# Cached-key scores of the sample rows moved under the key and value products, with the queries as weights

## What was changed

The query pair and query products come first behind the ConvFFN, the key and value products after them, with the second normalisation pass (buffers `tb[1]` and `mu`) between. When the queries are there, DVE spreads the sample rows' queries to `qd` and to `qdn`, where each sequence has 32 columns with zeros outside its 8 query columns, and gives the first handoff. PE waits for it behind the key/value pair. `cached_keys` takes `qdn` (128 x 32) as weights and the cached keys as moving operand, 512 columns at a time, and gathers the sequences of a column group in banks 6 and 7; three units run ahead of each of the key/value products 2 to 6 and behind that of c = 6. The key units have buffers of their own (`kb`, three). In branches 1 and 2 every token's scores against all four tokens' rows are computed, and DVE keeps the right ones by four masked sums. The scores lie with queries on partitions: the copies and transposes of `s_sb` and `sn_sb` go. Keys are reloaded in six pieces, with the bias tables between; `scores` waits for all six. SP's order of value units changes, and the sample exponential of ACT comes ahead of `exps(0)`.

```diff
-        ("ffn0", (21, 21, 12, 12), 0), ("kv", (3, 3, 3, 3), 0), ("q", (2, 2, 1, 1), 0),
-        ("att", (9, 9, 9, 9), 1), ("wo", (2, 2, 2, 2), 0), ("ffn1", (21, 21, 12, 12), 0)):
+        ("ffn0", (21, 21, 12, 12), 0), ("q", (1, 1, 2, 2), 0), ("kv", (3, 3, 3, 3), 0),
+        ("att", (5, 5, 4, 4), 1), ("wo", (2, 2, 2, 2), 0), ("ffn1", (21, 21, 12, 12), 0)):
...
-N_ATT = 36
+N_CACHE = 18
+Q_SLOT = (0, 1, 2, 3, 2, 3)
...
-        kst = [at(f"kst{i}", [P, T], F, o_f + 8448 + 4224 * i) for i in range(2)]
+        ada_bufs = tmp + [at(f"ada{i}", [P, T], F, o_f + 8448 + 4224 * i) for i in range(2)]
+        kst = [at(f"kst{i}", [P, T], F, o_f + 25600 + 4224 * i) for i in range(2)]
...
+        kb = [at(f"kb{i}", [P, UNIT], F, o_e + 4096 * i) for i in range(3)]
...
+        qdn = at("qdn", [P, 6, NS, 32], F, o_t + 1536)
...
-        ada_bufs = tmp + kst
+        kv_bufs = [tb[1], mu]
...
+            for c in range(4):
+                fetch(e, "q", Q_SLOT[c], c, 0)
+            e.wait_ge(FF[0]["state"], 2 * NJ)
+            e.dma_start(outs["cfo"][0], ostate[:, :, :]).then_inc(cfo_out[0], 16)
+
+            def key_unit(i):
+                if i >= 3:
+                    e.wait_ge(key_done, i - 2)
+                e.dma_start(kb[i % 3][:, :], ins["att"][i]).then_inc(key_in[i % 3], 16)
+
+            e.wait_ge(turned, 28)
+            for i in range(3):
+                key_unit(i)
+            for c in (4, 5):
+                fetch(e, "q", Q_SLOT[c], c, 1)
+
             def kv_fetch(c):
                 fetch(e, "kv", c % 4, c, c // 4)
 
-            for c in range(8):
+            for c in range(4):
                 kv_fetch(c)
-            e.wait_ge(FF[0]["state"], 2 * NJ)
-            e.dma_start(outs["cfo"][0], ostate[:, :, :]).then_inc(cfo_out[0], 16)
             for c in range(6):
                 e.wait_ge(job_free[c % 2], JB["k"] + c // 2 + 1)
                 e.dma_start(outs["kt"][c], kst[c % 2][:, :]).then_inc(kst_out[c % 2], 16)
-                if c < 4:
-                    kv_fetch(8 + c)
+                kv_fetch(4 + c)
+                if c >= 1:
+                    for i in range(3 * c, 3 * c + 3):
+                        key_unit(i)
             for n in range(18):
                 c, part = n // 3, n % 3
                 e.wait_ge(v_free[n % 2], n // 2 + 1)
@@ -704,11 +725,8 @@
                                 vst[n % 4][:, :, :]).then_inc(vst_out[n % 4], 16)
                 else:
                     e.dma_start(outs["v"][TP:T, cs], vst[n % 4][0:TSAM, 0, :]).then_inc(vst_out[n % 4], 16)
-                if n == 8:
-                    for s in (A0, A1):
-                        fetch(e, "q", s, s, 0)
-            for c in range(2, 6):
-                fetch(e, "q", c % 4, c, c // 4)
+                if n in (2, 5):
+                    kv_fetch(10 + n // 3)
...
+            for s in range(4):
+                e.wait_ge(used[s], n_split("kv", s, 2) + 1)
             for b in range(2):
                 e.wait_ge(kst_out[b], 48)
+            e.wait_ge(v_done, 18)
+            load_bias(0)
+            for u in range(6):
+                c = 2 * (u % 3) + u // 3
+                e.dma_start(kt[:, c, :], outs["kt"][c]).then_inc(att_in[0], 16)
+                if 1 <= u < 4:
+                    load_bias(u)
             for b in range(4):
                 e.wait_ge(vst_out[b], 16 * (5 if b < 2 else 4))
-            e.dma_start(kt[:, :, :], outs["kt"].rearrange("c p t -> p c t")).then_inc(att_in[0], 16)
+            e.dma_start(bsam[:, :, :], ins["bias_s"]).then_inc(att_in[3], 16)
             v = outs["v"]
             e.dma_start(v_sb[0][:, :, :], v[0:TP, 0:256].rearrange("(b p) n -> p b n", p=P)).then_inc(att_in[1], 16)
             e.dma_start(vn[:, :], v[TP:T, :]).then_inc(att_in[2], 16)
-            e.dma_start(bsam[:, :, :], ins["bias_s"]).then_inc(att_in[3], 16)
-
-            def load_bias(n):
-                e.dma_start(btab[:, n % 4, :, :], ins["bias_p"][n]).then_inc(b_in[n % 4], 16)
-
             for n in range(4):
-                load_bias(n)
-
-            for n in range(4, 8):
                 att_unit(n)
             e.dma_start(v_sb[1][:, :, :].rearrange("p (r b) n -> p r b n", r=4),
                         v[0:TP, 256:512].rearrange("(b p r) n -> p r b n", b=2, r=4)).then_inc(att_in[4], 16)
             for r in range(2):
                 e.dma_start(v_sb[2][64 * r:64 * r + 64, :, :],
                             v[0:TP, 512:768].rearrange("(i b r) n -> r i b n", b=8, r=2)[r]).then_inc(att_in[5 + r], 16)
-            for n in range(8, 22):
+            for n in range(4, 8):
                 att_unit(n)
             for n in (4, 5):
                 e.wait_ge(at_["nm"], 4 * (n - 4) + 4)
                 load_bias(n)
-            for n in range(22, N_ATT):
+                if n == 4:
+                    for m in range(8, 11):
+                        att_unit(m)
+            for n in range(11, N_CACHE):
...
+            e.wait_ge(handoff, 3)
+            nc.scalar.activation(lsam[:, :, :], lsam[:, :, :], ACT.Exp, bias=cols[:, 1, 0:1], accum_out=cols[:, 2, 0:1]
+                                 ).then_inc(handoff, 1)
             exps(0)
             exps(1)
...
-            act_ada(e, 3, Q_SHKV, ada_bufs)
+            act_ada(e, 3, Q_SHM1, ada_bufs)
+            for c in range(6):
+                e.wait_ge(used[Q_SLOT[c]], n_split("q", Q_SLOT[c], c // 4) + 1)
+                act_branch(qt[:, c, :], c, c // 2, 0.125)
+            act_ada(e, 4, Q_SHKV, kv_bufs)
...
-            dve_gain(e, ch, P_NKV, Q_SCKV)
-            e.wait_ge(wide_sb, 5)
-            dve_ada(e, ch, 3, Q_SHKV, ada_bufs)
-            e.wait_ge(h_hi_done, 32)
             e.wait_ge(mod_done, 28)
             dve_gain(e, ch, P_NM1, Q_SCM1)
+            e.wait_ge(wide_sb, 5)
+            dve_ada(e, ch, 3, Q_SHM1, ada_bufs)
+            e.wait_ge(h_hi_done, 32)
+            dve_gain(e, ch, P_NKV, Q_SCKV)
             e.wait_ge(cfo_out[0], 16)
+            dve_ada(e, ch, 4, Q_SHKV, kv_bufs)
+            for b in range(2):
+                e.wait_ge(job_free[b], JB["q"] + 3)
+                e.wait_ge(h_ready[b], 20)
+            e.memset(qdn[:, :, :, :], 0.0)
+            ch(e.memset(qd[:, :, :, :], 0.0))
+            e.tensor_copy(qd[0:64, :, :, 0], qt[0:64, :, TP:T])
+            ch(e.tensor_copy(qd[64:P, :, :, 1], qt[64:P, :, TP:T]))
+            for n in range(NS):
+                last = e.tensor_copy(qdn[:, :, n, 8 * (n % 4):8 * (n % 4) + 8],
+                                     qd[:, :, TS_ * n:TS_ * n + TS_, :].rearrange("p c t h -> p c (t h)"))
+            last.then_inc(handoff, 1)
+            for g in (1, 2):
+                e.wait_ge(key_done, 8 * g)
+                for t in range(TS_):
+                    m, src, dst = ident[:, I_T + t:I_T + t + 1], bank[5 + g][:, P * t:P * t + P], lsam[:, g, 0:P]
+                    if t == 0:
+                        ch(e.tensor_scalar(dst, src, m, None, ALU.mult))
+                    elif t < TS_ - 1:
+                        ch(e.scalar_tensor_tensor(dst, src, m, dst, ALU.mult, ALU.add))
+                    else:
+                        e.scalar_tensor_tensor(dst, src, m, dst, ALU.mult, ALU.add).then_inc(key_read, 1)
+            e.wait_ge(key_done, N_CACHE)
+            e.tensor_copy(lsam[:, 0, 0:P], bank[6][:, 0:P]).then_inc(key_read, 1)
...
-            e.wait_ge(handoff, 1)
-
-            for n in range(18):
-                s, k = n % 4, n // 4
-                e.wait_ge(landed[s], 16 * (n_land("att", s, k) + 1))
-                for pr in range(2):
-                    if n < 16:
-                        g, q0 = 1 + n // 8, TS_ * (n % 8)
-                        for t in range(TS_):
-                            cc = ((2 * g + pr) * TSAM + q0 + t) * 2
-                            mm = e.matmul(bank[6][:, cc:cc + 2], w_raw[s][:, (pr * TS_ + t) * P:(pr * TS_ + t + 1) * P],
-                                          qd[:, 2 * g + pr, q0 + t, :], start=True, stop=True)
-                    else:
-                        for nn in range(4):
-                            q0 = TS_ * (4 * (n - 16) + nn)
-                            cc = (pr * TSAM + q0) * 2
-                            mm = e.matmul(bank[6][:, cc:cc + 8], w_raw[s][:, (nn * 2 + pr) * P:(nn * 2 + pr + 1) * P],
-                                          qd[:, pr, q0:q0 + TS_, :].rearrange("p t h -> p (t h)"), start=True, stop=True)
-                mm.then_inc(att_used[s], 1)
-            e.wait_ge(att_in[0], 16)
-            for c in range(6):
-                mm = e.matmul(bank[7][0:TSAM, 64 * c:64 * c + 64], kt[:, c, TP:T], qd[:, c, :, :].rearrange("p t h -> p (t h)"),
-                              start=True, stop=True)
-            mm.then_inc(handoff, 1)
...
+            def new_keys():
+                e.wait_ge(att_in[0], 96)
+                for c in range(6):
+                    g, r = c // 2, slice(64 * (c % 2), 64 * (c % 2) + 64)
```

(59 more changed lines are left out.)

69 lines of the change are left out of this document (25 added, 44 removed).

## What the kernel has to compute

```python
hkv = _rmsnorm(x, p['norm_kv']) * (1 + sc) + sh
kv = (hkv @ p['w_kv']).reshape(N, T, 2, N_HEADS, HEAD_DIM)
...
h = _rmsnorm(x, p['norm_mix'][l]) * (1 + sc_m) + sh_m
q = (h @ w_q).reshape(N, T, N_HEADS, HEAD_DIM)
...
# sample rows, per branch: 129 keys at distance m * dil, from cache and new keys
s = jnp.einsum('nthd,ntmhd->nhtm', q, kg) * (HEAD_DIM ** -0.5)
logits = jnp.where(valid, s + bias_g.T, NEG_INF)
```

## Where the time went without the edit

| | |
|---|---|
| median of 3 runs | 2782.06 us (2777.21 to 2784.82) |
| profiled execution | 2784.69 us, of it the span 2782.9 us |
| mean granted TensorE clock | 0.94 |
| PE / DVE / ACT / POOL busy | 2613.9 / 1283.0 / 962.8 / 920.5 us |
| HBM read / written | 236.27 / 58.67 MB |

### One profiled run, no edit

The page is one execution under the profiler, slowest core; times in us unless marked ns, Lnnn a source line. Parts: engine busy times, 40 slices in busy tenths (PEclk is TensorE's granted clock), DMA queues, the critical chain, the costliest instruction groups (busy, mean ns, idle before and its releaser), DMA issues.

```text
span 2782.9 us, 41068 instructions
## 1 busy us (share of the span) xinstructions
PE 2613.9 (94%) x16462; PEld 2477.8 (89%) x16462; DVE 1283.0 (46%) x1517; ACT 962.8 (35%) x2198; POOL 920.5 (33%) x483
## 2 busy tenths in 40 slices
PE   5899989999999999999899888979999999999996
PEld 3777769999999999999899886869999999999996
DVE  3778875554344444444620304465643333333335
ACT  3311214443333433334520302322533333333333
POOL 1322215253344443433251300013444443333330
PEclk8999989999999999999899966579999999999997
DMA  7477540033334444422021262210111111111101
GB/s 270 158 214 205 160 143 31 1 141 133 115 144 155 155 155 155 155 76 76 16 98 47 77 211 84 71 60 16 53 54 46 46 46 47 46 46 46 41 30 69
DMA packets 90316, 270.71 MB, mean 97 GB/s; under 512 B 27584, under 2 KB 37504, under 8 KB 88352
## 3 DMA queue, kind: packets, MB, share of 16 engines
q1 hardware_dynamic: 90144, 268.11, 28.3%
HBM read 236.27 MB, written 58.67 MB: 106 GB/s over the span
## 4 chain that ended last, share of the span: by engine, by line
PE 81%; DVE 5%; issue 4%; DMA 4%; SPq 2%; ACT 2%; POOL 2%; POOLq 0%; DVEq 0%; ACTq 0%
PE bank L267 48%; PE bank L1487 17%; PE bank L286 4%; DMA w_raw<-in_ws 1%; PE bank L1653 1%; PE bank L1555 1%; PE bank L1720 1%; DMA w_raw<-in_att 1%; POOL w_lo L253 1%; PE bank L385 1%; PE bank L372 1%; PE bank L1581 1%; SPq L653 1%; PE bank L1596 1%; PE bank L309 1%
## 5 line engine op out<-in xcount | busy, mean ns | idle before, releaser
L267 PE MATMUL bank<-h_hi,w_hi 128*128 128x352 f32 x2832 | 617.6, 326 | 14.5 <-issue 8.6
L267 PE MATMUL bank<-h_hi,w_lo 128*128 128x352 f32 x2832 | 611.6, 323 | 0.0
L267 PE MATMUL bank<-h_lo,w_hi 128*128 128x352 f32 x2832 | 610.8, 324 | 0.0
L253 POOL TENSOR_TENSOR w_lo<-w_raw,w_hi 128x1024 fp32r<-128x1024 f32 x182 | 483.8, 2660 | 132.0 <-ACT w_hi L1035 118.6
L267 PEld LDWEIGHTS bank<-h_hi,w_hi 128*128 128x128 f32 x2832 | 481.2, 189 | 37.5 <-issue 27.8
L1138 DVE SCALAR_TENSOR_TENSOR cv<-u,cwb,cv 128x1072 f32<-128x1072 f32 x88 | 155.2, 1763 | 752.2 <-ACT cv L906 752.2
L249 POOL CAST w_hi<-w_raw 128x1024 fp32r<-128x1024 f32 x168 | 203.9, 1214 | 867.0 <-DMA w_raw<-in_ws 327.5
L267 PEld LDWEIGHTS bank<-h_hi,w_lo 128*128 128x128 f32 x2832 | 487.4, 188 | 0.0
L267 PEld LDWEIGHTS bank<-h_lo,w_hi 128*128 128x128 f32 x2832 | 481.7, 188 | 0.0
L480 ACT ACTIVATE tb<-bank,mod 128x352 f32<-128x352 f32 x552 | 260.5, 543 | 253.0 <-PE bank L1487 173.4
L787 POOL TENSOR_TENSOR z_lo<-cv,z_hi 128x1024 fp32r<-128x1024 f32 x44 | 110.4, 2509 | 473.8 <-ACT z_hi L924 473.8
(11 more groups left out here) (228 smaller groups left out, 2840.9 us busy)
## 6 DMA issues: line engine op xcount, KB each, us to landing
w_raw<-in_ws SPq DMA_DIRECT2D x182, 512.0 KB, 5.3
w_mod<-in_wm SPq DMA_DIRECT2D x72, 512.0 KB, 6.0
out_kvs<-in_cache SPq DMA_DIRECT2D x8, 4088.0 KB, 19.9
w_modf<-in_wm SPq DMA_DIRECT2D x40, 512.0 KB, 4.2
w_raw<-in_att SPq DMA_DIRECT2D x36, 512.0 KB, 3.5
shifts<-full SPq DMA_DIRECT2D x128, 129.5 KB, 2.4
x<-in_xt SPq DMA_DIRECT2D x8, 1056.0 KB, 10.3
out_kvs<-in_cache SPq DMA_DIRECT2D x8, 1016.0 KB, 9.2
```

What stands on the lines that cost most here:

```text
L253: e.tensor_tensor(w_lo[s][:, :], w_raw[s][:, :], w_hi[s][:, :].bitcast(F), ALU.subtract).then_inc(split[s], 1)
L267: mm = e.matmul(bank[3 * b + c][:, 0:CW], w[s][:, kk * P:(kk + 1) * P], a[:, kk, c * CW:(c + 1) * CW], start=(kk == 0 and q == 0), stop=(k ...
```

## Measured

Change in run time: -1.7%.

The changed kernel takes 2732.18 us (median of four runs, 2728.12 to 2738.5) against 2779.64 for the kernel before on the same chip: a ratio of 0.983, interval 0.981 to 0.985. It is 47.5 us faster. The forecast, 2740 with a range of 2721 to 2765, was 7.8 us too slow. The profiled execution took 2735.29 us, 49.4 less than that of before.

The account below looks back on a forecast made before the run. PE, busy 94% of the span, was taken to bound the kernel. Earlier scores 28.8, less entry 0.4, plus stall 8.1 and clock 6, gave 42.5 us off 2784.7; less 2.6 for the median, 2740, range 2721 to 2765.

Parts of the forecast that it names:

- Queries first: Behind the ConvFFN: four query products take 46.87 us, then a gap of 3.8 to 4.0 and a pair of 25.4, ending at 1483.7.
- The handoff wait: After the key/value pair: PE waits 10 us (bounds 2 and 11) while DVE's query copies take turns with POOL's weight splitting.
- Memsets beside POOL: In the query spreading: memsets, scaled to about 1.4 us, taken as not held by POOL; if held, the wait is 11.
- Keys moving: Cached-key scores between products: 0.86 us a unit; 5.1 us for three units at 1.2 GHz, 14.6 for the other fifteen.
- column groups run in turn: Rival for the cached-key scores: a unit's two matmuls run one after the other, 16 x 0.86 us more, 2754; chance 0.08.
- Reload: Before the first prompt score: SP reaches the keys 5.8 us after the last product; six pieces and four bias loads take 13.8.
- pieces don't overlap: Rival for the key reload: six pieces and four bias loads take 28 us instead of 14, 2754; chance 0.05.
- Entry to the attention: At the attention's start: sample exponential ahead of the first prompt exponential delays DVE's first normalise; cost 0.4 us, bounds 0 and 2.
- The stall: Inside the attention: PE's 8.1 us wait for a value unit goes, since units 8 to 10 are issued between two bias waits.
- the stall only moves: Rival in the attention: SP still waits for a maximum ahead of the last seven units; 14 us back, 2754; chance 0.05.
- The clock: In the attention: without the stall, two steps take 4.6 us instead of 7.6, 6 us gained; bounds minus 15 and plus 18.
- the rival on the slower side: Between key/value products: key units come late and starve PE; one product late costs 58 us, 2798; chance 0.04.

Follow-up runs that it names:

- early_fetch: Changed kernel with weight units 4 to 7 of the key/value products issued ahead on SP, not behind the evacuation of the first jobs; 2734.61 us, ratio 0.983.
- after_units_behind: Changed kernel with value units 8 and on issued behind both bias waits, as in the kernel before; 2728.94 us, ratio 0.981.
- keys_together: Changed kernel with all 18 key units behind product 6 in one go, three loaded ahead; 2751.82 us, ratio 0.989.
- late_keys: Changed kernel with the six key groups, and the wait for the spread queries ahead of them, one product later; 2721.57 us, ratio 0.979.
- kt_first: Changed kernel with the first steps' scores waiting only for the first key piece, and bias tables 1 to 3 issued behind the values; 2721.56 us, ratio 0.979.
- alt_groups: Changed kernel with key units in alternating order, so that consecutive units lie in different pairs of column groups; 2730.44 us, ratio 0.981.

## Afterwards

### Why the prediction was right, point by point

- **Queries first.** Right: 46.86 us, then a gap of 3.64 and a pair of 25.2. P was 1485.2 where the forecast, with a first mark 2.0 us earlier, had 1483.7.
- **The handoff wait (forecast 10, bounds 2 and 11; measured 4.62).** The mechanism was right and the term was mis-sized, by 5.4 us. The step that failed is "POOL has four units to split": by the handoff two had been fetched and were split, the third came late, because SP's order put it behind a key write. I had read the queue of POOL but not SP's place in front of it. `early_fetch` gave the forecast's 10 (9.62) once the units were there.
- **Memsets beside POOL.** The memset of `qdn` took 1.34 us, as scaled, while a subtraction of POOL (1482.07 to 1485.37) was under way. The Trainium skill (SBUF — State Buffer, Who interferes with whom) exempts memsets on trn2; the trace agrees.
- **Keys moving (forecast 19.7; measured 16.8).** The forecast was 2.9 us too high. 0.86 us for the two matmuls of a unit is what the 2.70 us groups show (0.90), so the step from the earlier trace rows held; what I missed is that units of different column groups run beside each other too, which made two groups 1.85. The first group at 1.2 GHz took 5.27 up to the next product, forecast 5.1. The rival that column groups run in turn is refuted by the 2.70 and 1.85. The rule of the Trainium skill (TensorE: Matmul & The Clock Gate, The mechanism) that a load overlaps running matmuls only where the row group differs would have given about 8 us more; the trace doesn't agree: in the group at 1507.15 loads of 0.11 us start at 1507.62 and 1508.04 while matmuls run that use all 128 rows as well, and the whole group takes 1.85.
- **Products.** 124.1 us instead of 123.0: those next to key groups took 11.85 instead of 11.7.
- **Reload.** SP began 5.6 us behind the last product (forecast 5.8) and kt landed 12.9 us after the first issue (13.8). Right, and with it the rival that pieces don't overlap is out.
- **Entry to the attention (forecast 0.4; measured 1.4).** First score to first transpose took 15.4 us instead of 14.0. The table load of 1.28 us, which lay under the sample scores before, was overlooked.
- **The stall (forecast 8.1).** Right in size, for a reason that was wrong: `after_units_behind` has none between the waits and no stall either, so it wasn't the three units between them; four more are ahead of them. That the stall only moves is refuted.
- **The clock (forecast 6, bounds -15 and 18; measured 0.3 in the profiled pair).** The stretch from the first group of sample values to the seventh did give 10.9 us, 2.8 more than the stall; the next six groups took 2.6 longer (42.6 against 40.0). The forecast carried the 6 us of two slow steps over as if the clock had fallen because of the stall. The repeats say that this term is near zero in the mean, and wide.
- **Key units in time.** No wait for one in after; the rival on the slower side didn't happen. `keys_together` shows what it looks like when it does.

- **Outside the change.** The forecast has nothing there without saying so. The profiled pair differs by 4.7 us: 2.0 longer ahead, within the spread of the first mark, and 6.7 shorter behind, which is regular between the two orders (3.3 to 6.8 by the traces) and not explained.

The sum came close because errors cancelled, which is luck: the costs of handoff, keys and reload were put 9.2 us too high, the gain of the attention 6.6 too high.

### What to carry to other kernels

When DVE has many small instructions between two stages of PE, look at what POOL has to do at that moment, and at which transfer POOL waits for: the same eight copies took 0.85 or 6.74 us. Put a wait on such a handoff one product later than the first place where its data could be used; `late_keys` bought 5.8 us by nothing but that. And when work leaves a stage that was covering a transfer, reckon the transfer's whole length (12.9 us here), then ask which part of it the first consumer needs: here one piece of six, worth 7.5 us.

### What the hardware showed that was not expected

- Matmuls with 32-column weights in four column groups, 512 columns moving: three units (twelve instructions) 1.85 us when spread over four groups, 2.70 over two; over two but issued one group after the other, 3.65. At 1.2 GHz that last order made no difference (5.25 and 5.33).
- A group of such matmuls behind a wait of 4.6 us ran at 1.2 GHz and took 5.33 us; without the wait 2.77.
- The attention of one and the same kernel differed by 6.1 us between two executions, 3.7 of it outside the stall, and over nine kernels with the same attention by 11.5 us. The granted clock differed with it: 0.76 in the shortest (173.4 us, `kt_first`), 0.70 in the longest (184.9, `alt_groups`). In the kernel with a quarter of the 2-column matmuls it still fell to 0.63 in a stretch of 20 us.
- From the first product of `wo` to the end the same instructions of PE took 880.4 to 883.4 us in nine traces and 886.7 to 887.2 in four; in the four, and in none of the nine, PE paused four times between products of the last ConvFFN.
